# A hybrid decoder layer with 32 experts on one core: layer norm and router computed with tokens on partitions while the projection runs

## The chip, the cores and the metric

One NeuronCore of a Trainium2 chip runs the whole program. The metric is the device time in microseconds of one execution. The kernel before takes 1475.55 us, the median of three runs (1474.75 to 1479.38).

## The reference

One decoder layer in fp32 for 288 tokens: 256 of a prompt and 32 of a sample group (8 sequences of 4). It has three sub-layers, each followed by `x <- LayerNorm(2**0.25 * x + sublayer(x))`: self-attention in two head groups, cross-attention into 256 memory tokens, and a mixture of experts:

```python
logits = x @ w_router + b_router                     # (288, 32)
top_val, top_e = top_k(logits, 4); gates = softmax(top_val)
# each token goes through its 4 experts, of 32:
gate, up = split(x_i @ w_gu[e] + b_gu[e])            # (1024 -> 2 x 1024)
act = (clip(up, -7, 7) + 1) * min(gate, 7) * sigmoid(1.702 * min(gate, 7))
y_i = act @ w_down[e] + b_down[e]                    # (1024 -> 1024)
out[token] += gate_weight * y_i
```

An expert's weights are 12 MB (8 MB of `w_gu`, 4 MB of `w_down`); the 32 experts have 384 MB, all of which is read.

## The kernel before

Each engine has its own written-out program; semaphores order them. Until the router, activations lie transposed: 1024 features as 8 blocks of 128 partitions (`KB = 8`), 288 tokens along the free axis.

**Weights.** SyncE (SP) issues all the weight loads. `ring` in SBUF has 12 slots of 1 MB, `area` has 4 more at its end. The first 6 slots (`EARLY`) take the items of the front part in the order of `plan_items()`; an item waits until the item 6 places before it has been used (`item_used`). The other slots hold activations of the front part at that time. An expert is 12 chunks of 1 MB: 8 of `w_gu` and 4 of `w_down`. Chunk i goes to slot i mod 16. The first 16 chunks (expert 0, and four of expert 1) are prefetched: chunk 6 after the first output projection, chunks 0 to 5 as the last six items are used, chunks 7 to 9 when the last block of the projection `y2` has been read, 12 to 15 behind them in the queue (they also wait for `bias_split`, VectorE's split of the expert biases into three bf16 parts), 10 and 11 after `x2_used`. Chunk 16 and all later ones wait in `slot_free` until the chunk 16 places before has been used in the last pass over its expert.

**Around the change.** The cross-attention ends with 8 blocks of sample keys and 8 of sample values (`mk`, `mv`), then the output projection `y2` with the four items `w_mo` (L517, `project_T`: for each of 8 feature blocks 8 matmuls of 128x128 by 288 tokens). VectorE adds the residual (L1997). The layer norm works in the transposed layout: TensorE sums over partitions with a matrix of 1/1024 for mean (L766) and variance (L774), VectorE subtracts, multiplies by 1/sigma and gamma (L2003, L2013, L2017), ScalarE squares, takes the root and adds beta (L1587, L1578, L1597). Then TensorE computes the logits (L917), and turns them and the tokens to rows (L507 is every transpose). Tokens are kept as three bf16 parts `tokn` whose sum is the fp32 value; ScalarE, VectorE and GpSimd split them (L1372, L2104, L439). VectorE finds the top 4 with their indices (L2122 to L2138), TensorE ranks the tokens of each expert (L940), and VectorE computes places and numbers of passes (L2143 to L2159).

**Expert passes.** A pass takes 64 seats or 32 of one expert. GpSimd builds the 0/1 matrix `pick` (L1312) and the gate matrix `gpick` (L1323). TensorE gathers (L977: 72 bf16 matmuls, 3 parts by 3 token chunks by 8 feature blocks), adds the bias (L1002) and `w_gu` (L1009), scatters the pass before (L965, L968), turns activations and gates (L1020, L1024), gathers for the next pass, and multiplies by `w_down` (L1036 for 64 seats, L1040 for 32). VectorE and ScalarE do the SwiGLU and the additions to `acc`. There are 35 passes for the 32 experts. In the end comes the third layer norm, with tokens on partitions.

## Time and profile before

| | us |
|---|---|
| median of 3 runs | 1475.55 |
| the profiled execution's own time | 1476.61 |
| its span, first to last instruction | 1474.8 |
| TensorE / VectorE / ScalarE / GpSimd busy | 1291.9 / 383.9 / 249.8 / 203.2 |
| last projection matmul of `y2` ends | 460.35 |
| first expert's first matmul (bias) starts | 503.73 |
| last `w_down` chunk has landed | 1449.72 |

The span is the time from the first to the last instruction; the execution's own time has 1.8 us more. The granted TensorE clock has a mean of 0.96 of the full 2.4 GHz. Times in the rows below are from the start of the span. Every fp32 matmul stands twice in the counts of instructions of TensorE.

### The profile page before, as it was taken

What the parts mean: (1) busy time and instruction counts of PE and PEld (TensorE: products, weight loads), DVE (VectorE), ACT (ScalarE), POOL (GpSimd) and SP (SyncE); (2) the same over time, 40 slices, a digit from 0 to 9 for tenths busy, and PEclk for the clock granted to TensorE, in tenths of its full rate; (3) what the DMA queues carried; (4) which work ended last, traced back from release to release, by engine and by line L of the source; (5) the groups of instructions that cost most, each with busy time, mean ns of one, the idle gap of its engine ahead of it and who ended that gap; (6) DMA issues with size and microseconds to landing.
All of it is one profiled execution on the core that took longest, in us unless ns stands there. A gap on an engine that the chain in (4) does not pass through costs nothing.

```text
span 1474.8 us, 26693 instructions
## 1 busy us (share of the span) xinstructions
PE 1291.9 (88%) x9989; PEld 660.1 (45%) x9989; DVE 383.9 (26%) x768; ACT 249.8 (17%) x565; POOL 203.2 (14%) x426
## 2 busy tenths in 40 slices
PE   7997888999888599998888998887999878899984
PEld 5786655777655343343232443332344223244431
DVE  2115453223342631121121211211122111222116
ACT  1134354021312310010010010100011000011102
POOL 2000000000011311121121121211121111121202
PEclk9999799999999899999999999999999999999997
DMA  8326158433497499999999999999999999999994
GB/s 293 114 90 232 58 196 286 150 104 125 171 321 300 185 405 415 418 416 417 416 416 411 393 417 415 417 417 418 382 416 417 418 417 416 415 381 416 417 416 161
DMA packets 117182, 482.33 MB, mean 327 GB/s; under 512 B 7962, under 2 KB 40898, under 8 KB 84098
## 3 DMA queue, kind: packets, MB, share of 16 engines
q1 hardware_dynamic: 115378, 475.30, 81.3%
q0 software_dynamic: 1664, 5.53, 1.1%
q8 instruction: 76, 1.25, 0.3%
q10 hardware_dynamic: 48, 0.13, 0.0%
q14 instruction: 16, 0.13, 0.0%
HBM read 475.29 MB, written 5.64 MB: 326 GB/s over the span
## 4 chain that ended last, share of the span: by engine, by line
PE 49%; SPq 19%; DMA 19%; DVE 6%; issue 5%; ACT 2%; POOL 0%; DVEq 0%; ACTq 0%; POOLq 0%; PEldq 0%
PE bank L517 13%; PE bank L1009 12%; DMA area<-in_w_gu 10%; SPq L1105 9%; SPq L1107 9%; DMA ring<-in_w_gu 6%; PE bank L1036 6%; PE bank L526 4%; PE bank L507 3%; PE bank L977 2%; DMA area<-in_w_down 2%; PE bank L831 1%; ACT area L1372 1%; DMA ring<-in_w_mo 1%; PE bank L1040 1%
## 5 line engine op out<-in xcount | busy, mean ns | idle before, releaser
L1009 PE MATMUL bank<-ring,area 128*32 128x256 f32 (+1 forms) x2304 | 317.6, 505 | 59.5 <-DMA ring<-in_w_gu 59.2
L1009 PEld LDWEIGHTS bank<-ring,area 128*32 128x32 f32 (+1 forms) x2304 | 106.8, 128 | 256.5 <-issue 123.4
L2242 DVE TENSOR_SCALAR area<-bank 128x512 f32<-128x512 f32 (+1 forms) x35 | 20.5, 585 | 752.3 <-PE bank L1009 752.3
L1372 ACT ACTIVATE area<-bank 128x512 f32<-128x512 f32 (+7 forms) x306 | 129.9, 446 | 422.6 <-PE bank L1036 136.9
L517 PE MATMUL bank<-ring 128*128 128x288 f32 x640 | 162.0, 411 | 7.9 <-PE bank L517 4.3
L517 PEld LDWEIGHTS bank<-ring 128*128 128x128 f32 x640 | 121.3, 192 | 46.6 <-issue 13.1
L1036 PE MATMUL bank<-ring,area 128*64 128x512 f32 x640 | 141.7, 595 | 0.0
L1009 PE MATMUL bank<-area 128*32 128x256 f32 (+1 forms) x832 | 115.6, 481 | 19.8 <-DMA area<-in_w_gu 19.5
L2229 DVE TENSOR_TENSOR area<-area,bank 128x512 f32<-128x512 f32 (+1 forms) x180 | 110.4, 678 | 9.8 <-PE bank L965 9.8
L1716 ACT ACTIVATE area<-area 128x512 f32<-128x512 f32 (+1 forms) x35 | 19.0, 544 | 524.7 <-DVE area L2242 524.7
L1317 POOL COPY area<-area 128x3 f32 x35 | 6.5, 187 | 682.8 <-PE bank L1024 681.7
L977 PE MATMUL bank<-area 128*128 128x64 bf16 x2592 | 83.5, 194 | 9.9 <-POOLq L1314 8.6
L977 PEld LDWEIGHTS bank<-area 128*128 128x128 bf16 x2592 | 79.3, 99 | 12.8 <-POOLq L1314 8.7
L1323 POOL TENSOR_SCALAR area<-area 128x128 f32<-128x128 f32 x105 | 83.0, 800 | 7.5 <-POOL area L1318 7.5
L1036 PEld LDWEIGHTS bank<-ring,area 128*64 128x64 f32 x640 | 44.2, 137 | 81.0 <-issue 79.9
L1009 PEld LDWEIGHTS bank<-area 128*32 128x32 f32 (+1 forms) x832 | 38.2, 122 | 93.1 <-DMA area<-in_w_gu 45.4
L965 PE MATMUL bank<-area 64*128 64x512 f32 x288 | 73.8, 632 | 0.9 <-ACT area L1372 0.9
L507 PE MATMUL bank<-consts,ring 128*128 128x128 f32 (+2 forms) x344 | 44.0, 281 | 11.8 <-DMA ring<-in_x_prompt 7.2
L1779 DVE COPY area<-bank 128x512 f32<-128x512 f32 (+3 forms) x55 | 34.4, 631 | 49.9 <-PE bank L507 29.2
L507 PEld LDWEIGHTS bank<-consts,ring 128*128 128x128 f32 (+2 forms) x344 | 38.4, 142 | 18.9 <-issue 15.2
L1312 POOL TENSOR_SCALAR area<-area 128x64 bf16<-128x64 f32 x105 | 45.1, 448 | 7.5 <-POOL area L1307 7.5
L965 PEld LDWEIGHTS bank<-area 64*128 64x128 f32 x288 | 25.6, 192 | 43.6 <-issue 43.6
(215 smaller groups left out, 1005.3 us busy)
## 6 DMA issues: line engine op xcount, KB each, us to landing
ring<-in_w_gu SPq DMA_DIRECT2D x192, 1024.0 KB, 19.3
ring<-in_w_down SPq DMA_DIRECT2D x96, 1024.0 KB, 24.4
area<-in_w_gu SPq DMA_DIRECT2D x64, 1024.0 KB, 20.6
area<-in_w_down SPq DMA_DIRECT2D x32, 1024.0 KB, 20.5
ring<-in_w_in SPq DMA_DIRECT2D x12, 1024.0 KB, 9.8
ring<-in_w_mkv SPq DMA_DIRECT2D x8, 1024.0 KB, 10.7
ring<-in_cache_k SPq DMA_DIRECT2D x16, 512.0 KB, 5.1
ring<-in_cache_v SPq DMA_DIRECT2D x16, 512.0 KB, 5.6
```

The source lines that it names most:

```text
L507: last = pe.transpose(ps[0:cols, at:at + rows], src, C("ident", 0, rows, rows))
L517: last = pe.matmul(ps[:, 0:n], w[:, k, col:col + P], src[:, k, 0:n], start=(k == 0), stop=(k == KB - 1))
L526: last = pe.matmul(ps[0:r, 0:256], src[:, k, a:a + r], w[:, k, :], start=(k == 0), stop=(k == KB - 1))
L965: pe.matmul(bank[COMB_BANK[2 * c + h]][:, :], selT[rows, P * c:P * c + P], y_s[rows, :], start=True, stop=True).then_inc(comb, 1)
L977: last = pe.matmul(bank[0][:, CAP * m:CAP * m + CAP], tokn[:, part, c, P * m:P * m + P], pick[:, c, :], start=(c == 0 and part == 0), stop ...
L1009: last = pe.matmul(bank[1 + j][kind * t:kind * t + kind, 0:width], xgT[:, k, 0:kind], w[:, D * j + width * t:D * j + width * t + width], s ...
L1036: last = pe.matmul(bank[4][64 * h:64 * h + 64, :], actT[:, f % 4, 64 * (f // 4):64 * (f // 4) + 64], w[:, r, 512 * h:512 * h + 512], start ...
L1105: sp.dma_start(dst, gu_src(e, j)).then_inc(s, 16)
L1107: sp.dma_start(dst.rearrange("p (r n) -> p r n", r=2), dn_src(e, j - KB)).then_inc(s, 16)
L1323: pool.tensor_scalar(gpick[:, c, :], slots_now, rcol[:, c:c + 1], gcol[:, c:c + 1], ALU.is_equal, ALU.mult).then_inc(pool_step, 1)
L1372: return act.activation(out, in_, ACT.Copy, scale=scale)
L2229: dve.tensor_tensor(a, a, ps, ALU.add).then_inc(added, 1)
```

## The change

- The residual, the statistics and the router run during the projection `y2`, with tokens on partitions. For each feature block m, VectorE adds the residual as soon as the block is full; in the middle of the next block TensorE turns it (two 128x128 transposes and a 32-row matmul with the identity) into banks 3 to 7, and VectorE takes `bn_stats` of it. The sample tokens go to two groups of 32 partitions.
- The logits come from the raw residual: `raw_logits` multiplies it by `wr`, in four column groups. Layer norm is folded into the router's weights and bias: gamma * w_router less its mean over the features (`wr`), and b_router plus the sum of beta * w_router (`crow`). GpSimd makes the products and four-step sums (8 operations) behind the copies of L1251; TensorE sums over partitions in a new bank fill `("router",)` between `mem_score(1)` and the turning of `mk` block 0; VectorE subtracts behind `mem_front(1)`.
- A mask of the top 4 comes from `match_replace` on the logits (the four highest are replaced by a marker), not from indices.
- Tokens are kept as fp32 `z = (y - mean) / sigma`, not as three bf16 parts. A pass gathers with 6 fp32 matmuls of 512 columns; ScalarE copies the seats out, TensorE turns them with 4 transposes in the middle of the `w_down` matmuls, VectorE multiplies by gamma and adds beta (2 operations of 128x512). The first pass has its own `pick`, made by VectorE.
- `acc` is set to alpha * LN(y) by VectorE behind the first seats. `ln2_g` and `ln2_b` are also loaded as full rows on all partitions, by two loads of 512 KB on GpSimd's queue, ahead of those of `b_gu`. The bias row is broadcast to all partitions. The loads of chunks 12 to 15 move ahead of 7 to 9 in SP's queue. The bias matmuls move behind chunk 3 of `w_gu`.

The core of the diff (declarations, the final norm's views and the semaphores are cut):

```diff
@@ tensor engine @@
             mem_score(0)
             mem_score(1)
+            pe.wait_ge(router_sums, 8)
+            ps, full = open_fill(("router",))
+            for i, one in enumerate(("one1024", "one")):
+                last = pe.matmul(ps[:, NE * i:NE * i + NE], C(one), wsum[:, i, :], start=True, stop=True)
+            last.then_inc(full, 1)
             turn_keys(0, "mk")
...
-            for i in range(4):
-                w = arrived(("w", "mo", i))
-                for h in range(2):
-                    project_T(("y2", 2 * i + h), w, P * h, oT, T)
-                used()
-            mean_fill(1, "y2")
-            var_fill(1)
+            def turn_y2(m):
+                cols, h = slice(P * (m // 2), P * (m // 2) + P), m % 2
+                pe.wait_ge(y2_read, m + 1)
+                if m >= 2:
+                    pe.wait_ge(stats_read, m - 1)
+                for c in range(2):
+                    pe.transpose(bank[4 + 2 * c + h][:, cols], yT[:, m, P * c:P * c + P], C("ident"))
+                pe.matmul(bank[3][NS * h:NS * h + NS, cols], yT[:, m, NPT:T], C("ident"), start=True, stop=True).then_inc(y2_turned, 1)
+            def raw_logits(blocks):
+                for m in blocks:
+                    last = pe.matmul(bank[2][NE * (m % 4):NE * (m % 4) + NE, 0:T], wr[:, m, :], yT[:, m, :], start=(m < 4), stop=(m >= 4))
+                return last
+            for m in range(KB):
+                if m % 2 == 0:
+                    w = arrived(("w", "mo", m // 2))
+                if m >= 2:
+                    pe.wait_ge(y2_read, m - 1)
+                for k in range(KB):
+                    if k == 4 and m:
+                        turn_y2(m - 1)
+                        if m == 4:
+                            raw_logits(range(4))
+                        if m == 7:
+                            raw_logits(range(4, 7))
+                    last = pe.matmul(bank[m % 2][:, 0:T], w[:, k, P * (m % 2):P * (m % 2) + P], oT[:, k, :], start=(k == 0), stop=(k == KB - 1))
+                last.then_inc(y2_full, 1)
...
-            def gather(n):
-                pe.wait_ge(sel_ready, n + 1)
-                for m in range(KB):
-                    for c in range(3):
-                        for part in range(3):
-                            last = pe.matmul(bank[0][:, CAP * m:CAP * m + CAP], tokn[:, part, c, P * m:P * m + P], pick[:, c, :], ...)
+            def gather():
+                for c in range(3):
+                    for h in range(2):
+                        if c < 2:
+                            token, rows = pick[:, c, :], z[:, c, 512 * h:512 * h + 512]
+                        else:
+                            token, rows = pick[0:64, 2 + h, :], z2
+                        last = pe.matmul(bank[0][64 * h:64 * h + 64, :], token, rows, start=(c == 0), stop=(c == 2))
+                return last
@@ sync engine @@
-            for m in range(KB):
-                await_read(sp, ("y2", m))
+            sp.wait_ge(bias_split, 1)
+            for i in range(RING, ALL):
+                chunk(1, i)
+            sp.wait_ge(y2_read, KB)
             sp.wait_ge(mqx_done, 1)
             for i in range(EARLY + 1, EARLY + 4):
                 chunk(0, i)
-            sp.wait_ge(bias_split, 1)
-            for i in range(RING, ALL):
-                chunk(1, i)
@@ gpsimd @@
+            for i, (to, at) in enumerate(((wr, 24), (w_router, 32))):
+                pool.tensor_tensor(to, w_router, by_feature(at), ALU.mult).then_inc(router_sums, 1)
+                ... (three more additions, of 128, 64 and 32 columns, each waiting for the one before)
             await_fill(pool, ("mst", 1))
+            for i, name in enumerate(("ln2_g", "ln2_b")):
+                pool.dma_start(ln2[:, i, :], A[name].broadcast_to([P, D])).then_inc(ln2_in, 16)
@@ vector engine @@
             copy(bgu[64:96, :], bgu_r[64:96, :]).then_inc(bias_split, 1)
-            add_residual("y2", 1, x1T)
-            layer_norm(1, 24, None)
...
+            dve.wait_ge(stored, 16 * 2)
+            step(dve.memset(mv, 1.0))
+            def block_stats(m):
+                cols, h = slice(P * (m // 2), P * (m // 2) + P), m % 2
+                dve.wait_ge(y2_turned, m + 1)
+                for c in range(2):
+                    step(dve.bn_stats(stats[:, c, m, :], bank[4 + 2 * c + h][:, cols]))
+                step(dve.bn_stats(stats[tail[h], 2, m // 2, :], bank[3][tail[h], cols]))
+            for m in range(KB):
+                dve.wait_ge(y2_full, m + 1)
+                dve.scalar_tensor_tensor(yT[:, m, :], x1T[:, m, :], ALPHA, bank[m % 2][:, 0:T], ALU.mult, ALU.add).then_inc(y2_read, 1)
+                if m:
+                    block_stats(m - 1)
...
+            def seats_scale(n):
+                dve.wait_ge(seats_turned, n + 1)
+                dve.tensor_tensor(xgT, bank[0][:, :].rearrange("p (k s) -> p k s", k=KB), by_seat(24), ALU.mult).then_inc(seats_scaled, 1)
+                dve.wait_ge(seats_scaled, n + 1)
+                dve.tensor_tensor(xgT, xgT, by_seat(32), ALU.add).then_inc(xg_ready, 1)
```

## Rows read from the trace of the kernel before

**Rows 1.** The page, 40 equal slices of the span: GB/s that the DMA engines moved.
```profile
GB/s 293 114 90 232 58 196 286 150 104 125 171 321 300 185 405 415 418 416 417 416 416 411 393 417 415 417 417 418 382 416 417 418 417 416 415 381 416 417 416 161
```

**Rows 2.** Windows: length, PE, PEld, DVE, ACT, POOL busy, PEclk, DMA share, GB/s.
```profile
450.00:460.00 10.00, 9.70 (x41) 7.26 (x39) 0.91 (x2) 0.00 (x0) 0.00 (x0) 1.00 0.29 107
...
490.00:500.00 10.00, 2.21 (x42) 2.21 (x43) 9.43 (x28) 2.29 (x4) 5.21 (x8) 0.50 0.16 65
...
505.00:510.00 5.00, 5.00 (x26) 1.67 (x24) 1.32 (x3) 0.00 (x0) 1.68 (x5) 1.00 0.54 197
...
530.00:535.00 5.00, 5.00 (x28) 1.78 (x26) 0.00 (x0) 0.60 (x1) 0.00 (x0) 1.00 0.97 349
...
810.00:815.00 5.00, 5.00 (x28) 1.72 (x24) 0.00 (x0) 0.54 (x1) 0.00 (x0) 1.00 0.69 257
...
1300.00:1305.00 5.00, 5.00 (x28) 1.78 (x26) 0.00 (x0) 0.60 (x1) 0.00 (x0) 1.00 0.57 208
```

**Rows 3.** Chain that ended last, by time: start us, us, what.
```profile
413.20 12.30 DMA ring<-in_w_mo
...
425.74 9.70 PE bank L517 x32
...
435.74 8.01 PE bank L517 x32
...
452.34 8.01 PE bank L517 x32
...
504.35 13.76 PE bank L1009 x64
...
532.05 8.15 PE bank L1009 x37
...
1425.23 24.49 DMA area<-in_w_down
```

**Rows 4.** Timeline of SP's first issues of the stream: start, length, what.
```profile
506.12 3.76 SPq L1105 DMA_DIRECT2D ring<-in_w_gu  x3
```

**Rows 5.** Timeline of the cross-attention: TensorE, VectorE and GpSimd.
```profile
353.94 1.24 POOL L1251 COPY area<-ring 128x32 f32<-128x32 f32 x8 [114.53 <-ACT ring L1372]
354.40 3.69 PE L803 MATMUL bank<-area,ring 128*128 128x256 f32 x16 [1.07 <-ACT ring L1372]
...
414.09 1.47 POOL L1258 DMA_DIRECT2D area<-in_b_gu  x3 [58.90 <-PE bank L507]
...
423.60 1.22 DVE L2085 CAST area<-area 96x2048 bf16<-96x2048 f32 x1
...
433.24 0.46 DVE L1997 SCALAR_TENSOR_TENSOR ring<-ring,bank 128x288 f32<-128x288 f32 x1
433.28 0.53 POOL L1192 MEMSET area<- 128x512 f32 x1 [8.32 <-DMA out_mem_k_prompt<-area]
```

**Rows 6.** Groups of GpSimd additions by form: busy us, mean ns.
```profile
L1353 POOL TENSOR_TENSOR area<-area,ring 128x512 f32<-128x512 f32 x1 | 1.7, 1657 | 0.1
...
L1351 POOL TENSOR_TENSOR area<-area,ring 128x512 f32<-128x512 f32 x1 | 1.3, 1262 | 2.0 <-ACT area L1755 2.0
```

**Rows 7.** TensorE: transposes, logits, a pass's gather and down (timeline; the first from the chain).
```profile
376.00 1.76 PE bank L507 x16
...
408.88 1.92 PE L852 MATMUL bank<-ring,area 128*32 128x512 f32 x16 [0.53 <-ACT area L1372]
...
474.38 5.73 PE L917 MATMUL bank<-ring,area 128*32 128x288 f32 x16 [3.85 <-ACT ring L1597]
...
483.77 0.37 DVE L2122 MAX8 area<-area 128x8 f32<-128x32 f32 x3
...
800.52 2.27 PE L977 MATMUL bank<-area 128*128 128x64 bf16 x72
...
802.72 7.09 PE L1036 MATMUL bank<-ring,area 128*64 128x512 f32 x32
```

**Rows 8.** A window in the first block of the projection, columns as in rows 2.
```profile
428.00:430.00 2.00, 2.00 (x6) 1.43 (x5) 1.94 (x3) 0.00 (x0) 0.00 (x0) 0.50 1.07 387
```

More of the change, by code:

```diff
@@ L941, in _ @@
[L941 to L951 removed]
+            for c in range(2):
+                for j in range(2):
+                    await_read(pe, ("mko", c, j))
@@ new lines, in _ @@
+            last.then_inc(logits_done, 1)
+            pe.wait_ge(zeroed, 18)
+            pe.wait_ge(route_ready, 1)
+            rank = bank[1]
+            pe.matmul(rank[:, 0:NE], tri16, mask16[:, 0, :], start=True, stop=True)
+            pe.matmul(rank[:, NE:2 * NE], one16, mask16[:, 0, :], start=True, stop=False)
+            pe.matmul(rank[:, NE:2 * NE], tri16, mask16[:, 1, :], start=False, stop=True)
+            for d in range(2):
+                pe.matmul(rank[0:2 * NS, 2 * NE:3 * NE], one16[:, 0:2 * NS], mask16[:, d, :], start=(d == 0), stop=False)
@@ L2148, in _ @@
+            settle()
+            for c in range(4):
+                r = P if c < 2 else 64
+                last = dve.tensor_scalar(pick[0:r, c, :], C("iota", 1, 1 + CAP, r), rankm[0:r, c, 0:1], None, ALU.is_equal)
+            last.then_inc(first_pick, 1)
+            step(copy(tokens_of, ps[0:1, 3 * NE:4 * NE]))
+            step(dve.tensor_scalar(halves_of, ps[0:1, 3 * NE:4 * NE], 1.0 / NARROW, None, ALU.mult))
             settle()
@@ L2300, in _ @@
             for h in range(2):
[L2301 removed]
+                step(copy(acc_end[:, 512 * h:512 * h + 512], acc2[32 * h:32 * h + 32, :]))
             final_scale(1)
```

428 lines of the change are left out of this document (222 added, 206 removed).

## The prediction

> **What bounds the kernel now.** I read the page's slices first. From slice 15 on the DMA engines move about 416 GB/s until the end, and before that the rate goes up and down [rows 1]. So the program has two halves: a front part bounded by TensorE and its partners, and a stream of expert weights bounded by the DMA. What an engine does in a pass is free as long as the stream doesn't wait for it, and what counts is when the stream starts.
>
> The windows show the seam. In 450 to 460 us the DMA moves 107 GB/s, in 490 to 500 us 65: the free slots are full, and SP waits for the first expert chunk to be used [rows 2]. SP issues chunk 16 at 506.12 [rows 4]; 197 GB/s in 505 to 510 us are 0.99 MB, at 416 GB/s 2.4 us, so bytes flow from 507.6, 1.5 us after the issue. Behind it come 368 chunks, the last of which lands at 1425.23 + 24.49 = 1449.7 [rows 3]. The tail of the last pass and the third layer norm is 25.1 us to the end of the span, and isn't changed in its amount.
>
> The stream has a few holes in which it waits for TensorE: 349 GB/s in 530 to 535 us is (416 - 349) x 5 / 416 = 0.8 us. In 810 to 815 us 257 GB/s is 1.9 us, in 1300 to 1305 us 208 is 2.5; these two are the first and the last of three such holes [rows 2]. They are where an expert has a second pass: the ring holds 16 chunks, 12 of them this expert's, and none comes free in the first pass.
>
> In the chain by time the front part is a row of TensorE's projections. The one break is at 413.20: TensorE waits 12.30 us (with work of its own until about 423) for the first `w_mo` item, then the four items take 9.70, 8.01, 8.01 and 8.01 us with 0.29 between, until 452.34 + 8.01 = 460.35 [rows 3]. So the end follows from three moments: the start of the projection S (425.74), its end E (460.35), and the moment when the stream flows on behind the prefetched chunks (507.6).
>
> **The change, part by part.**
>
> *Router weights folded.* GpSimd's copies end at 353.94 + 1.24 = 355.2 [rows 5]. Then come 8 operations, of 256, 128, 64 and 32 columns twice. An addition of 512 columns takes 1.26 to 1.66 us [rows 6], a copy of 32 columns about 0.15 [rows 5]; so 0.68, 0.39, 0.25 and 0.17, twice is 3.0, with 8 waits of 0.1 it is 3.8: done at 359.0. TensorE's scores end at 354.40 + 3.69 = 358.1 [rows 5], so it waits 0.9 and adds 0.2 for two matmuls; behind it stand the turning of the keys and the whole cross-attention. VectorE's two operations stand behind the same wait, ahead of the division of the first head, and cost up to 0.5 beside it. I take 1.3 us on the path. Bounds: 0.3 (GpSimd is early enough) and 4 (the sums take twice my price).
>
> A word on this from the Trainium skill, GPSIMD Engine Reference, section Specifications: GpSimd's way to SBUF is shared with VectorE and they contend when VectorE has two SBUF inputs. The two additions of one size differ by 1.3 times [rows 6]; by that the sums would take 5.0 us and the forecast be 1.2 us later.
>
> *Two loads of ln2 rows, 1 MB.* They are issued right where `b_gu` is issued now, at 414.09 [rows 5], that is while the first `w_mo` item is what TensorE will wait for [rows 3]. The DMA is at its limit there, so I charge the megabyte at 416 GB/s: 2.5 us. Nothing at least (they slip into gaps), 8.3 at most: the one load or store on this queue whose end shows, the key output, let GpSimd wait 8.32 us for 1 MB [rows 5]. I take 2.5, since SP's own loads share the engines with it. S = 425.74 + 1.3 + 2.5 = 429.5.
>
> *The residual, now inside the projection.* VectorE's split of the biases (from 423.60) ends at 433.2, and only then comes the first residual, though its block is full by 430; GpSimd's wait for the key output ends at 433.28 too [rows 5]. Before, nobody needed that residual. Now TensorE needs it in the middle of block 1, at S + 4.85 + 2.4 = 436.8. Both releases shift with S and with the loads, to about 437.2, then memset and residual 0.6: 437.8. TensorE stands 1.0 us (0 to 3). Afterwards VectorE has 4 us per block for 0.46 us of residual and three small statistics, and doesn't hold it.
>
> *Turning and raw logits inside the projection.* A transpose takes 0.11 (16 in 1.76) [rows 7]; two and a matmul of 128 columns about 0.45, seven of them 3.2 us. The logits before took 5.73 for 8 matmuls that waited for ScalarE, at least 0.48 each; now the four column groups can run side by side, as the 8 matmuls of 512 columns by 32 do in 1.92 us, 0.24 each [rows 7]. I take 1.1 for seven, 3.4 if they go in series. E = 429.5 + (460.35 - 425.74 = 34.6) + 3.2 + 1.1 + 1.0 = 469.4, 9.0 us later than before.
>
> Here a rule of the Trainium skill speaks against the change. The granted clock is 0.50 in 428 to 430 us, 1.2 GHz [rows 8], after TensorE had waited for `w_mo`, and the first item took 9.70 - 8.01 = 1.7 us more [rows 3]. TensorE: Matmul & The Clock Gate, section What's actually happening: the throttled clock is the default, and only activity releases it. By it a longer wait for `w_mo` and a stand in block 1 could pay those 1.7 us twice; the forecast would be 1.7 us later.
>
> *From E to the stream.* Gone are mean, variance, normalising, turning and splitting the tokens. At E ten chunks of the prefetch are still to be issued: 5, 12 to 15, 7 to 9, 10 and 11 (the last two when the last block is turned, under 2 us later). At 1.0486 MB / 0.416 = 2.52 us each they keep the DMA busy to 469.4 + 0.1 + 1.5 + 25.2 = 496.2. The stream flows on without a hole if chunk 16 is issued by 494.7, 25.3 us after E. What lies in between: residual 0.5, turning and last logits 1.0, statistics and root 2.0, about 12 small operations for logits, maxima and mask (three maxima take 0.37 [rows 7]) 2.0, rank 0.6, ranks and first `pick` 1.0, gather 2.7 (below), copy, four transposes and two scalings 2.5, the first chunk 1.7, 16 hand-offs of 0.1: 15.6 us as an estimate, 5 more with TensorE at half clock as in 490 to 500 us [rows 2]. So the DMA hides it, with 4 to 10 us to spare; this cover would be gone with fewer chunks outstanding. Filling `acc` and the expert order also stand there on VectorE, about 15 us, beside the first expert's 13.76 us of `w_gu` [rows 3].
>
> The stream flows on at 496.2 instead of 507.6: 11.4 us earlier. The hole at 530 us goes too, since TensorE is then ahead of the DMA: 0.8.
>
> *In each pass.* The gather of 72 matmuls took 2.27. The six new ones are 64 columns wide, as the 16 of the down step that take 7.09, 0.44 each: 2.66. With four transposes (0.44) a pass has 0.83 us more on TensorE. That is covered: a 64-seat pass takes 27.7 us of TensorE (504.35 to 532.05 [rows 3]) while its 12 chunks take 12 x 2.52 = 30.2 of DMA. VectorE's two scalings (1.4 us) end before the down step does. Only the three second passes pay: 3 x 0.83 = 2.5 us.
>
> **Sum.** -11.4 - 0.8 + 2.5 = -9.7 us. The profiled execution took 1476.61 (span 1474.8 and 1.8 around it), which gives 1466.9; the median of the runs is 1.1 lower: 1466.
>
> **Rivals.**
> *The front pays nothing* (for: GpSimd's sums are small, the loads may find gaps at 410; against: the DMA is full from 412 on): S at 426.1 moves E and the stream 3.4 us forward: 1462.
>
> *The bias split holds the projection.* If the ln2 loads take the 8.3 us of the key output and `b_gu` queues behind them on GpSimd's queue, the split ends 5.8 us later, the first residual with it, and E: 1472. For: the same queue, 8.32 in its one row. Against: `b_gu`'s loads before came in time.
>
> *The router chain is not short* (slower). From 460.35 to the issue at 506.12 it took 45.8 us. If fp32 gather, scalings, hand-offs, a cold TensorE and waits on ScalarE's copies kept it so long, chunk 16 would go out at 515.2: +9.1 + 2.5, 1487. It costs from 25.3 us on, and the change is slower from 35. Against: over 20 of the 45.8 us were layer norm and token splitting, which have gone.
>
> *It doesn't do what it says*: TensorE falls behind the stream in 64-seat experts, at more than 2.5 us added per pass; at 3 us the second passes alone give back 9 us instead of 2.5: 1472 or a little more. Against: 0.83.
>
> **Chances.** Forecast 0.63 (alone 1462 to 1470), free front 0.14, late split 0.13, slower chain 0.06, slow passes 0.04. What a measurement can't tell from no change is 4.4 us: faster 0.8, same 0.12, slower 0.08. The range takes in the free front with 2 us and the late split with 1: 1460 to 1473.
>
> **What would show it.** The first L517 row of the projection at 429 to 430, its end at 468 to 471, with a wait for VectorE's residual in the first item. GpSimd's eight operations ending near 359. SP's issue of chunk 16 before 495, and no window under 400 GB/s from E + 2 to 800 us. The first w_gu matmul 13 to 20 us after E. The holes at the second passes 0.8 us longer each. The last `w_down` landing at 1440. The forecast is wrong if E is beyond 474, or the DMA rests between E and the stream.

## The result and the profile after

The changed kernel takes 1471.87 us (median of 16 runs, 1465.25 to 1475.48), the one before 1475.9 (16 runs): ratio 0.9973, 95% interval 0.9962 to 0.9985. That is 4.0 us less, where 9.7 were forecast. Its profiled execution took 1475.48, with a span of 1473.7.

This execution is the slowest of the 16, so its absolute times mislead. Part of what separates executions lies ahead of everything that the change touches: GpSimd's eight copies of the sample queries start at 353.94 before [rows 5], at 354.93 here, and between 350.36 and 356.47 over the executions below in which nothing ahead of them was changed (348.16 to 356.56 over all; e3, e5, e6, e9 and e13 put GpSimd's sums ahead of them). I call this start M and count from it.

From the page after (row as in [rows 1]): the stream starts in the same slice, and slice 15 is fuller.

```profile
GB/s 287 120 90 217 73 187 284 162 90 140 150 315 200 417 416 418 417 415 415 417 418 383 398 416 417 417 418 416 379 397 418 418 417 415 417 354 410 418 415 144
```

The chain that ended last, by time (columns as in [rows 3]), of the kernel after:

```profile
418.08 11.70 DMA area<-in_b_gu
429.80 1.23 DVE area L2134
...
439.86 0.47 DVE ring L2162
440.37 0.44 PE bank L932 x2
...
446.32 4.08 PE bank L953 x16
450.39 0.22 PE bank L932 x2
450.61 0.34 PE bank L933 x2
...
471.53 2.15 PE bank L953 x8
...
482.47 4.71 PE bank L1013 x12
...
1411.13 24.64 DMA ring<-in_w_gu
1435.81 1.94 PE bank L1050 x16
1437.74 3.71 PE bank L999 x8
...
1443.40 2.87 PE bank L1013 x12
...
1448.71 1.90 PE bank L1089 x16
```

L953 is the projection (L517 in [rows 3]), L932 and L933 turn a block of y2, L1013 is the gather, L999 the scatter of the pass before. The projection ends at 471.53 + 2.15 = 473.7. The chain runs through `b_gu`, its split and the residual at 439.86. At the end it goes from a `w_gu` chunk through TensorE's last pass; before, it went through the last `w_down` chunk [rows 3].

The timeline of the same kernel (start, length, what; idle time and its releaser in brackets):

```profile
354.93 1.25 POOL L1305 COPY area<-ring 128x32 f32<-128x32 f32 x8 [32.84 <-ACT ring L1443]
356.23 0.61 POOL L1316 TENSOR_TENSOR ring<-area,vec 128x256 f32<-128x256 f32 x1
...
359.80 0.25 POOL L1322 TENSOR_TENSOR area<-ring 128x32 f32<-128x32 f32 x1
360.11 0.63 PE L890 MATMUL bank<-area,consts 128*128 128x32 f32 x4 [1.02 <-POOL area L1322]
...
431.61 7.68 PE L953 MATMUL bank<-ring 128*128 128x288 f32 x24 [7.22 <-DMA ring<-in_w_mo]
...
440.37 0.44 PE L932 MATMUL bank<-consts,ring 128*128 128x128 f32 x2 [1.08 <-DVE ring L2162]
...
493.42 5.48 SPq L1157 DMA_DIRECT2D ring<-in_w_gu  x4
...
787.25 1.99 PE L999 MATMUL bank<-area 64*128 64x512 f32 x8
...
791.56 2.94 PE L1013 MATMUL bank<-area 128*64 128x512 f32 x12
794.44 3.65 PE L1085 MATMUL bank<-ring,area 128*64 128x512 f32 x16
798.02 0.66 PE L1020 MATMUL bank<-consts,area 128*128 128x128 f32 x4
...
811.46 5.57 SPq L1159 DMA_DIRECT2D area<-in_w_down  x4
816.36 1.99 PE L999 MATMUL bank<-area 64*128 64x512 f32 x8
825.67 9.83 SPq L1157 DMA_DIRECT2D ring<-in_w_gu  x8
```

SP issues chunk 16 at 493.42 (506.12 before, [rows 4]), 19.7 us after the end of the projection. A pass of 64 seats runs from its first scatter matmul (L999) at 787.25 to the next one's at 816.36, 29.1 us.

And its windows (columns as in [rows 2]):

```profile
428.00:430.00 2.00, 0.00 (x0) 0.00 (x0) 0.20 (x1) 0.00 (x0) 0.00 (x0) 0.51 1.09 299
430.00:432.00 2.00, 0.39 (x1) 0.42 (x2) 1.97 (x2) 0.00 (x0) 0.00 (x0) 0.50 1.07 409
...
436.00:438.00 2.00, 2.00 (x10) 1.58 (x9) 1.97 (x2) 0.00 (x0) 1.76 (x7) 1.00 1.10 349
...
480.00:490.00 10.00, 6.61 (x28) 2.38 (x28) 5.42 (x25) 4.93 (x12) 2.21 (x6) 0.67 1.02 427
...
800.00:805.00 5.00, 5.00 (x26) 1.67 (x24) 0.13 (x1) 0.60 (x1) 0.00 (x0) 1.00 0.66 277
805.00:810.00 5.00, 5.00 (x28) 1.81 (x26) 0.00 (x0) 0.00 (x0) 0.00 (x0) 1.00 0.96 311
...
825.00:830.00 5.00, 5.00 (x28) 1.74 (x26) 1.38 (x2) 0.00 (x0) 2.09 (x6) 1.00 0.93 338
830.00:835.00 5.00, 5.00 (x80) 2.52 (x80) 0.00 (x0) 0.60 (x1) 0.00 (x0) 1.00 0.98 351
```

The DMA doesn't rest behind the projection (427 GB/s in 480 to 490 us), and the hole of 530 us is gone. A hole is a stretch in which the stream of weights runs below its 416 GB/s. But at each expert with a second pass there are now two holes: one at 800 to 810 as before, and one at 825 to 835, where the kernel before ran at full rate. Together they are 4.65 us at this expert, 4.95 and 6.31 at the other two; before 2.58, 3.15 and 3.19.

One table for all runs. S is the first projection matmul, E its end, "16" SP's issue of chunk 16. Holes are the sum of (416 - GB/s) x 5 / 416 over all 5-us windows from 510 to 1435 us (windows above 416 count against it). Tail is the time from the landing of the last `w_down` chunk to the end of the span. The ratio is to the kernel before, timed beside it on the same chip (its medians there: 1474.8 to 1476.3). e0_after_again is the changed kernel, unaltered, once more; its profiled execution is called the second one below. For e7, 4.4 us of its holes are the window of 510 to 515 us, in which its chunk 16 is only just issued.

```
run                      us (runs)     ratio (95%)              M       S-M    E-M    16-M   holes  tail  span-M
before                   1475.9 (16)   -                        353.94  71.8   106.4  152.2   9.2   25.1  1120.9
after                    1471.87 (16)  0.9973 (0.9962-0.9985)   354.93  76.7   118.7  138.5  14.2   27.7  1118.8
e0_after_again           1470.77 (12)  0.9973 (0.9962-0.9984)   350.36  75.8   118.2  137.9  12.5   26.8  1115.6
e1_ln2_late              1467.66 (6)   0.9951 (0.9932-0.9969)   351.42  73.6   115.0  134.9  13.0   26.5  1113.1
e2_split_between         1471.37 (8)   0.9963 (0.9950-0.9976)   355.62  77.7   119.8  137.8  13.9   24.8  1116.4
e3_fold_early            1471.57 (12)  0.9966 (0.9954-0.9978)   353.93  76.9   118.7  138.7  13.5   26.7  1116.8
e4_short_passes          1463.36 (6)   0.9911 (0.9897-0.9926)   355.6   77.1   118.9  138.6   6.0   24.2  1106.8
e5_three                 1468.14 (10)  0.9952 (0.9931-0.9973)   348.16  75.2   116.4  137.7  12.7   27.6  1114.7
e6_prefetch              1465.39 (6)   0.9930 (0.9908-0.9951)   355.54  73.1   114.0  135.3  17.7   26.7  1113.4
e7_before_loads          1480.46 (10)  1.0022 (1.0008-1.0037)   355.19  76.2   111.0  157.7  14.5   25.1  1127.5
e8_before_long_pass      1487.1 (5)    1.0083 (1.0068-1.0098)   352.65  73.3   106.2  150.3  14.7   26.4  1126.4
e8b_before_long_pass     1489.63 (6)   1.0083 (1.0066-1.0099)   356.0   72.7   105.6  149.7  16.0   26.7  1127.5
e9_bgu_late              1463.32 (6)   0.9927 (0.9911-0.9944)   350.94  70.7   113.6  133.9  14.3   25.3  1110.3
e9b_bgu_late             1468.41 (8)   0.9949 (0.9924-0.9974)   356.56  70.8   113.5  134.9  16.8   24.8  1110.1
e10_prefetch_only        1469.56 (9)   0.9968 (0.9953-0.9982)   352.39  77.3   118.9  139.0  17.2   25.4  1115.1
e11_no_turn              1467.07 (6)   0.9945 (0.9924-0.9966)   351.84  76.5   118.7  138.4  10.1   25.5  1112.7
e12_after_gather_split   1469.19 (8)   0.9948 (0.9929-0.9968)   356.47  76.1   118.6  138.5   8.1   28.0  1112.4
e13_best_gather_split    1461.71 (6)   0.9895 (0.9879-0.9912)   355.8   70.8   113.5  134.9  12.6   26.8  1107.0
```

### The profile page after: what moved, and what is told of

The parts are those of the page before. It is cut to its first block, busy times and chain, and to the rows that moved or that the text cites. A ratio compares the mean times of both kernels' runs of the same rounds, so it can differ in the third digit from the quotient of the medians.

```text
span 1473.7 us, 22843 instructions
## 1 busy us (share of the span) xinstructions
PE 1325.3 (90%) x7958; PEld 621.3 (42%) x7958; DVE 438.0 (30%) x862; ACT 237.8 (16%) x537; POOL 218.8 (15%) x468
## 3 DMA queue, kind: packets, MB, share of 16 engines
q8 instruction: 62, 1.02, 0.3%
## 4 chain that ended last, share of the span: by engine, by line
PE 54%; SPq 19%; DMA 14%; DVE 7%; issue 4%; ACT 2%; POOL 0%; DVEq 0%; ACTq 0%; POOLq 0%
PE bank L1050 14%; PE bank L532 11%; SPq L1157 9%; SPq L1159 9%; DMA area<-in_w_gu 7%; DMA ring<-in_w_gu 6%; PE bank L1085 6%; PE bank L541 4%; PE bank L1013 4%; PE bank L522 3%; PE bank L953 2%; PE bank L1089 2%; PE bank L846 1%; PE bank L999 1%; DMA area<-in_b_gu 1%
## 5 line engine op out<-in xcount | busy, mean ns | idle before, releaser
L1050 PE MATMUL bank<-ring,area 128*32 128x256 f32 (+1 forms) x2304 | 307.6, 489 | 47.0 <-DMA ring<-in_w_gu 45.4
L1443 ACT ACTIVATE area<-bank 128x512 f32<-128x512 f32 (+4 forms) x295 | 124.3, 441 | 518.7 <-PE bank L1085 153.6
L532 PE MATMUL bank<-ring 128*128 128x288 f32 x512 | 131.0, 414 | 4.2 <-PE bank L532 3.4
L1050 PE MATMUL bank<-area 128*32 128x256 f32 (+1 forms) x832 | 114.4, 481 | 11.4 <-DMA area<-in_w_gu 11.1
L532 PEld LDWEIGHTS bank<-ring 128*128 128x128 f32 x512 | 98.0, 193 | 35.5 <-issue 7.9
L1013 PE MATMUL bank<-area 128*64 128x512 f32 (+1 forms) x432 | 107.7, 616 | 2.8 <-DVE area L2202 1.5
L1385 POOL COPY area<-area 96x64 bf16 x35 | 8.2, 234 | 662.5 <-PE bank L1072 662.2
L999 PE MATMUL bank<-area 64*128 64x512 f32 x288 | 79.1, 671 | 1.0 <-ACT area L1443 1.0
L1085 PEld LDWEIGHTS bank<-ring,area 128*64 128x64 f32 x640 | 42.4, 136 | 88.1 <-issue 88.1
L2236 DVE TENSOR_TENSOR area<-bank,vec 128x512 f32<-128x512 f32 x36 | 24.9, 692 | 177.2 <-PE bank L1020 177.2
L1381 POOL TENSOR_SCALAR area<-area 64x64 f32<-64x64 f32 (+1 forms) x140 | 62.6, 465 | 7.5 <-POOL area L1375 7.5
L1825 DVE COPY area<-bank 128x512 f32<-128x512 f32 (+3 forms) x55 | 34.4, 631 | 49.7 <-PE bank L522 29.1
L1013 PEld LDWEIGHTS bank<-area 128*64 128x64 f32 (+1 forms) x432 | 25.1, 136 | 56.7 <-issue 56.1
L999 PEld LDWEIGHTS bank<-area 64*128 64x128 f32 x288 | 27.3, 204 | 46.5 <-issue 46.5
```

What stands on the lines that cost most here:

```text
L532: last = pe.matmul(ps[:, 0:n], w[:, k, col:col + P], src[:, k, 0:n], start=(k == 0), stop=(k == KB - 1))
L999: pe.matmul(bank[COMB_BANK[2 * c + h]][:, :], selT[rows, P * c:P * c + P], y_s[rows, :], start=True, stop=True).then_inc(comb, 1)
L1013: last = pe.matmul(bank[0][64 * h:64 * h + 64, :], token, rows, start=(c == 0), stop=(c == 2))
L1050: last = pe.matmul(bank[1 + j][kind * t:kind * t + kind, 0:width], xgT[:, k, 0:kind], w[:, D * j + width * t:D * j + width * t + width], s ...
L1085: last = pe.matmul(bank[4][64 * h:64 * h + 64, :], actT[:, f % 4, 64 * (f // 4):64 * (f // 4) + 64], w[:, r, 512 * h:512 * h + 512], start ...
L1381: pool.tensor_scalar(pick[0:r, c, :], slots_now[0:r, 0:CAP], rcol[0:r, c:c + 1], None, ALU.is_equal).then_inc(pool_step, 1)
```

## The experiments

The theory after the result: the front works as forecast, but the loads cost more than bandwidth, and a second pass pays for a longer pass twice. The rival: the front costs through other things (the bias split, the fold).

### What the front costs

**e1_ln2_late**: the two loads of ln2 rows behind those of `b_down`.

```diff
-            for i, name in enumerate(("ln2_g", "ln2_b")):      # ahead of b_gu
-                pool.dma_start(ln2[:, i, :], A[name].broadcast_to([P, D])).then_inc(ln2_in, 16)
...
                 pool.dma_start(y_s[64 * h:64 * h + NE, :], A["b_down"]...).then_inc(late_in, 16)
+            for i, name in enumerate(("ln2_g", "ln2_b")):
+                pool.dma_start(ln2[:, i, :], A[name].broadcast_to([P, D])).then_inc(ln2_in, 16)
```

> The changed kernel with the two loads of the ln2 rows (1 MB) issued behind those of b_down instead of ahead of b_gu. My theory: these loads delay the first w_mo item by 4.3 us (it landed at 431.6 instead of 425.7, of which 1.6 is the later cross-attention) and b_gu with it; here the projection starts near 427.3, ends near 469.4 instead of 473.7, and the time falls by 4 us against the changed kernel. Rival one, the bias split alone holds the projection: it would end at 435 instead of 439.7 and give the same end with a wait of 2 us or more in block 1. Rival two, the stream of expert weights is limited later, by the passes: the end of the projection moves, the time by less than 1.5 us.

Measured: S - M 73.6 against 76.7 and 75.8 in the two executions of the kernel after, E - M 115.0 against 118.7 and 118.2, and 1467.66 us.

**e7_before_loads**: the kernel before with two loads of 512 KB more at this place. Beside them GpSimd takes over two waits of the changed kernel ahead of the loads, and ScalarE waits for them behind the logits; the edit shows the loads alone.

```diff
+            for i, name in enumerate(("ln2_g", "ln2_b")):
+                pool.dma_start(area[:, 5632 + D * i:5632 + D * i + D], A[name].broadcast_to([P, D])).then_inc(extra_in, 16)
```

> The kernel before with two loads of 512 KB added at the place where the changed kernel has those of the ln2 rows, into a region that is free at that time; nothing uses them. My theory: the first w_mo item lands 4 us later (429.7 instead of 425.5), the projection ends near 464.5, and the time rises by 4 us against before. By my forecast's price it would be 2.5 us, by the rival that they slip into gaps 0.

Measured: S - M 76.2 against 71.8 and E - M 111.0 against 106.4, so 4.4 and 4.6 us for one megabyte; the medians differ by 4.2 (1480.46 and 1476.29). Its span - M is 6.6 above before, but this is the slowest of its ten executions. TensorE's timeline shows where:

```profile
431.39 9.86 PE L518 MATMUL bank<-ring 128*128 128x288 f32 x32 [6.83 <-DMA ring<-in_w_mo]
```

TensorE stands idle for the first `w_mo` item for 6.83 us. In the kernel before the same row has 2.78; the 12.30 us in [rows 3] are the item's load on the chain, beside which TensorE still worked, and that load is 16.68 here.

One execution of the kernel before is a weak yardstick for S. Those of e8 and e8b have the same front up to here, and in them TensorE waits 3.06 and 2.43 us for the last memory values and then not for `w_mo` at all; the granted clock was 0.50 in 420 to 422 us of e8, behind that wait, and 1.00 from 424 on, so that the first item takes 8.00 us and not 9.70:

```profile
425.96 8.00 PE L517 MATMUL bank<-ring 128*128 128x288 f32 x32 [1.07 <-DVE ring L431]
```

So S - M of the front before is 71.8, 73.3 and 72.7, but E - M is 106.4, 106.2 and 105.6. Against all three the loads of e7 cost 2.9 to 4.4 us at S and 4.6 to 5.4 at E. In the changed kernel moving them gives back 2.2 to 3.1 us in S - M and 3.2 to 3.7 in E - M.

**e2_split_between**: VectorE's bias split in five parts between blocks 0 to 4 of the projection.

```diff
-            dve.wait_ge(bias_in, 16 * 3)
-            step(copy(bgu[:, :], bgu_f[:, :]))
...
+                for i, block_at in enumerate((0, 1, 2, 3, 4)):
+                    if block_at == m:
+                        split_part(i)
```

> The changed kernel with the five steps of the bias split put between the feature blocks 0 to 4 of the projection, behind the statistics, so that the first residual doesn't wait for them. If the late split held the projection (the rival of the prediction), its end moves by up to 6 us. My theory after the trace: TensorE stood only 1.1 us for the first residual at 440.4, because w_mo was late too; the end of the projection moves by 1.1 us to 472.6 and the time by 1 us, which the timing hardly shows.

Measured: no gain that the runs can tell (1471.37). The stall of TensorE in block 1 goes, but the start of the projection stays where it was (S - M 77.7), and its end is no earlier (E - M 119.8). VectorE's timeline and the chain's first step in this run:

```profile
435.00 0.06 DVE L2149 MEMSET area<- 128x6 f32 x1 [9.19 <-DMA out_mem_k_prompt<-area]
...
440.79 1.22 DVE L2137 CAST area<-area 96x2048 bf16<-96x2048 f32 x1
```

```profile
415.50 17.73 DMA ring<-in_w_mo
...
433.36 8.96 PE bank L953 x24
```

With the split away, the key output is what ends VectorE's wait, at 435.0, and the projection waits for `w_mo` until 433.36.

**e3_fold_early**: GpSimd's eight sums behind the load of the router weights.

```diff
             pool.dma_start(brow, A["b_router"].broadcast_to([P, NE])).then_inc(router_in, 16)
+            def by_feature(at):                # the whole fold, moved up
+                return vec[:, at:at + KB].unsqueeze(2).broadcast_to([P, KB, NE])
```

> The changed kernel with the eight GpSimd operations on the router's weights moved ahead of the copies of the sample queries, behind the load of the router's weights (near 262 us). My theory: TensorE's wait of 2 us at 358.1 to 360.1 goes, everything until the end of the projection comes 1.5 to 2 us earlier (end near 472), and the time falls by 1.5 to 2 us. Rival: the wait for w_mo swallows it, since its load is bound by the DMA; then the end stays at 473.7.

Measured: nothing on the median (1471.57). GpSimd's sums run at 251.93 to 255.77, and TensorE's wait of 1.02 us for them is gone, yet the first pair of sample scores starts 25.10 us after M instead of 25.32 (24.69 before). So the fold costs 0.6 us: 0.2 by GpSimd's wait, and 0.4 that stay, with VectorE's two operations and TensorE's two matmuls; these were not separated. TensorE now waits 0.42 and 0.76 us for VectorE instead.

**e5_three**: e1, e2 and e3 together.

> The changed kernel with all three: ln2 loads late, bias split between the blocks, router weights folded early. By the first runs the loads are worth 7 us of the end of the projection in the profile and 4 us in the medians, the fold 1, the split 1: start of the projection 424 to 425, end 464 to 465, chunk 16 issued near 484.5, time 1465 to 1466. Rival: the three don't add up, since the key output and the last attention matmuls hold the start at 425; then as with the late loads alone, 1467.5.

Measured: 1468.14, as e1 alone. E - M is 116.4, 1.8 to 2.3 earlier than in the kernel after, but 1.4 later than in e1: on its chain stand the last memory values, and TensorE waits 1.75 us in block 1.

**e9_bgu_late**, and again as **e9b_bgu_late**: e5 with the three `b_gu` loads behind the key output as well, the split in blocks 2 to 5, and chunks 12 to 15 ahead of chunk 5.

```diff
-            for part in range(3):
-                pool.dma_start(bgu_f[32 * part:32 * part + 32, :], A["b_gu"][0]).then_inc(bias_in, 16)
...
             pool.dma_start(halves(O["mem_k_prompt"]), mknat).then_inc(stored, 16)
+            for part in range(3):
+                pool.dma_start(bgu_f[32 * part:32 * part + 32, :], A["b_gu"][0]).then_inc(bias_in, 16)
```

> As e6, but the three loads of b_gu (768 KB) are issued behind the store of the memory keys, so that w_mo has the DMA nearly to itself, the split runs in blocks 2 to 5, and chunks 12 to 15 are issued ahead of chunk 5. My theory: w_mo lands 2 to 4 us earlier than in e6, and the time is 1462 to 1463. Rival: the store of the memory keys and the last attention matmuls hold the first residual and the start; then as e6, 1465.

> e9 once more, as the yardstick of e13 on one chip: 1462.5 to 1464.5.

Measured: S - M 70.7 and 70.8, 1.1 and 1.0 under the kernel before: with all five loads of this queue off the place, nothing of the delay of the projection's start is left. E - M is 113.6 and 113.5, since the turns, the logits and a stall (1.94 and 1.78 us) lie inside the projection. span - M 1110.3 and 1110.1 agree, while the medians are 1463.32 and 1468.41; but the two executions of the kernel after differ by 3.2 us in span - M, so neither number alone tells 3 us. The repeat's median lies outside the 1462.5 to 1464.5 expected of it.

### What the passes cost

**e4_short_passes**: a gather without the middle tokens and no turning of the seats.

```diff
-                gather().then_inc(picked, 1)
+                gather((0, 2)).then_inc(picked, 1)
...
-                        turn_seats(n + 1)
+                        pe.wait_ge(seats_ready, n + 2)
+                        pe.sem_inc(seats_turned, 1)
```

> The changed kernel, but in each pass the gather leaves out the middle 128 tokens (2 of its 6 matmuls) and the four transposes of the seats are left out, so the experts compute on wrong rows; a 64-seat pass is 1.6 us shorter on TensorE, about as long as before the change. My theory: the holes in the stream around the three second passes shrink from 14 us in sum to about 9, as before the change, the tail behind the last w_gu chunk by 1 us, and the time falls by 5 to 6 us. Rival: the holes come from something else (SP's issue, the seats' scaling on VectorE, which stays); then they stay at 13 to 14 and the time falls by 1 us at most.

**e11_no_turn**: only the second of these edits.

> The changed kernel without the four transposes of the seats in the passes (the experts compute on stale rows), the gather whole: a 64-seat pass is 0.66 us shorter. With e4 (1.64 us shorter, 7.4 us less time) this gives the price per us of pass: my theory is a steady price of 4 to 5 us of time for 1 us of pass, three second passes, each paid in the pass and in refilling the ring behind it, and the tail; here 2.5 to 3.5 us less than the changed kernel, 1467.5 to 1468.5. Rival: a threshold; nothing for the first 0.7 us, all of it beyond.

**e8_before_long_pass**, and again as **e8b_before_long_pass**: the kernel before with a longer gather.

```diff
-                for m in range(KB):
+                for m in list(range(KB)) + [0, 1, 2, 3, 4]:
```

> The kernel before, with the gather of each pass lengthened: feature blocks 0 to 4 are gathered twice (45 more bf16 matmuls, 1.4 us at full clock), which is what the change adds to a 64-seat pass. My theory: only the second passes and the tail pay, since a 64-seat pass of 29.1 us is still under 30.2 us of DMA. The holes in the stream rise from 9 us by 4 to 5, the tail by 1 to 1.5, the time by 5 to 6 us. By the forecast's own price (three second passes at what a pass gets longer) it would be 4.2; if the passes are covered, under 1.

> The same kernel as e8 once more. If its median of 1487 was of that chip or of few runs, it comes to 1480 to 1482 as the profiled execution did; if the longer pass costs 12 us, it stays at 1486 to 1488.

The gather in e8, from its timeline (2.27 in [rows 7]):

```profile
798.28 3.58 PE L977 MATMUL bank<-area 128*128 128x64 bf16 x117
```

Measured, as a dose: e11 takes 0.7 us from each pass and gains 2.9 us in span - M against e0 (6.1 against the first execution) and 3.7 to 4.8 in the median. e4 takes 1.6 (0.86 of gather, the rest of turning and the gaps around it) and gains 8.8 in span - M against e0 (12.0 against the first), 7.4 to 8.5 in the median. e8 adds 1.3 and loses 5.5 and 6.6 in span - M. All the differences sit in holes (e11 10.1, e4 6.0; e8 14.7 and 16.0 against 9.2) and in the tail. So a microsecond in each pass costs 4 to 5.5 us of kernel here (2.9 / 0.7, 8.8 / 1.6, 5.5 / 1.3), where the forecast had 3. That is the low end: against the first execution it is 7.5 to 8.7, and by the medians 4.6 to 6.9 for e4 and e11. Every one of these is above 3. In its other runs e8 stands 12.3 and 13.6 us above the kernel before (medians), more than twice what its profiled executions show; each profiled one is among the lowest of its runs. What is lost in the others stays open, since no trace shows them.

**e12_after_gather_split**: the kernel after, with one third of the gather ahead of the down step, the other two behind its second part, and the turning one part later. TensorE does the same work.

```diff
-                gather().then_inc(picked, 1)
+                gather((0,))
...
                     if i == 1:
-                        turn_seats(n + 1)
+                        gather((1, 2)).then_inc(picked, 1)
+                    if i == 2:
+                        turn_seats(n + 1)
```

> The changed kernel, but of the six gather matmuls of a pass four (chunks 1 and 2 of the tokens) stand behind the first two w_down chunks, and the turning of the seats behind the third. The pass is as long as before this edit, the places of w_down chunks come free 2 us earlier. My theory: each second pass costs twice, once by its length and once because the next w_down chunk waits for the gather ahead of the down step; the second hole (1.7 us, three of them) goes nearly, the first stays; holes 9 to 10 us in sum instead of 12.5 to 14, time 3 to 4 us less than the changed kernel: 1467 to 1468. Rival: TensorE stands for ScalarE's copy or VectorE's additions, the pass gets 1 us longer, and the time stays or rises.

Its windows:

```profile
805.00:810.00 5.00, 5.00 (x26) 1.70 (x24) 0.00 (x0) 0.00 (x0) 0.00 (x0) 1.00 0.74 270
...
825.00:830.00 5.00, 5.00 (x24) 1.28 (x20) 0.00 (x0) 0.60 (x1) 1.41 (x5) 1.00 1.03 419
830.00:835.00 5.00, 5.00 (x58) 2.36 (x60) 1.39 (x2) 0.60 (x1) 1.03 (x3) 1.00 1.02 418
```

Measured: the second holes are gone (419 and 418 GB/s), holes 14.2 and 12.5 become 8.1, below the kernel before, and the ratio goes from 0.9973 to 0.9948, some 3.7 us (the two intervals just touch). This is the cause of the second hole. In the kernel after, SP has issued the four `w_down` chunks of the next expert, into places that the second pass's `w_gu` step frees, by 811.46 + 5.57 = 817.0. Then it waits until 825.67 for the place of this expert's first `w_down` chunk, which comes free only in the second pass's down step, and the whole gather stands ahead of that step. From the second pass's scatter (816.36) to the issue it is 9.3 us; in e12 it is 7.3 (817.70 to 824.99).

### What the prefetch leaves

**e6_prefetch**: e5 with the split ahead of and in the first blocks, and chunks 12 to 15 issued ahead of chunk 4. **e10_prefetch_only**: the kernel after with that order of issues alone.

```diff
             for i in range(EARLY):
+                if i == 4:
+                    sp.wait_ge(bias_split, 1)
+                    for j in range(RING, ALL):
+                        chunk(1, j)
...
-            sp.wait_ge(bias_split, 1)
-            for i in range(RING, ALL):
-                chunk(1, i)
```

> As e5, with two steps of the split ahead of the first residual and the rest in blocks 0 to 2, and chunks 12 to 15 issued ahead of chunk 4 in SP's queue, so that they load while the projection runs, where the DMA was idle (105 GB/s from 460 to 470 us). My theory: behind the end of the projection (465) only 6 chunks stay, 15 us; now the router chain (about 20 us to the issue of chunk 16) ends last, the stream flows on at about 486.5 instead of 492: 5 us less than e5, 1460 to 1461. Rival: the loads share the DMA with w_mo and hold the projection, or TensorE, now 16 chunks behind, makes the holes larger; then no gain over e5.

> The changed kernel with one edit: chunks 12 to 15 are issued ahead of chunk 4 (in the projection, behind the bias split) and not behind chunk 5. My theory: the stream flows on when the router chain lets chunk 16 go, 21 us after the end of the projection instead of 27, and the time falls by 4 to 5 us against the changed kernel, 1466 to 1467, less 1.5 for a hole near 515 us, as in e6. Rival: the holes at the second passes grow as TensorE lags more; then 1 us or nothing.

e10 by its windows:

```profile
505.00:510.00 5.00, 2.61 (x14) 0.77 (x10) 3.63 (x6) 0.84 (x2) 0.00 (x0) 1.00 1.03 419
510.00:515.00 5.00, 4.94 (x23) 1.46 (x23) 2.12 (x4) 1.59 (x5) 2.76 (x5) 1.00 0.79 314
515.00:520.00 5.00, 5.00 (x26) 1.77 (x24) 1.39 (x2) 0.00 (x0) 2.08 (x6) 1.00 0.79 252
520.00:525.00 5.00, 5.00 (x26) 1.72 (x24) 0.00 (x0) 0.60 (x1) 0.00 (x0) 1.00 0.96 367
```

Measured: e10 fills the slow slots during the projection and gets nothing for it (1469.56, 0.9968): the bytes come back as a hole of 3.8 us at 510 to 525. TensorE sets the pace there: in 505 to 510 it is busy 2.61 of 5 us, waiting for VectorE between the first expert's steps, and the ring doesn't empty. e6 has a median of 1465.39, but its projection already starts 2.1 us earlier than e5's (S - M 73.1 and 75.2) with the same loads ahead of it, and its holes are 5.1 longer; e10 says that the order of issues by itself brings nothing.

**e13_best_gather_split**: e9 with e12's order of the gather.

> e9 with the edit of e12. The hole near 515 us (1.3 us) is also a wait for the place of a w_down chunk. My theory: 3.5 to 5 us less than e9: 1458.5 to 1460. Rival as in e12: 1463 or more.

Measured: 1461.71 us, ratio 0.9895 (0.9879 to 0.9912), 14 us under the kernel before: the fastest of all, though not the 1458.5 to 1460 that was expected. Its chain by time:

```profile
430.76 3.31 issue
434.06 0.45 DVE ring L2166
...
478.13 5.61 PE bank L1013 x12
```

Two things are still in it. TensorE stands 1.88 us in block 1 for a residual at 434.06; the trace names no releaser, but GpSimd's wait for the key output ends at 434.16, and VectorE waits for the same output. And there is a hole of 3.5 us at 510 to 525.

## Why the prediction was right and wrong

**The front's mechanism: right.** Chunk 16 goes out 19.7 us after E (forecast 15.6, or 20.6 with a cold TensorE; the gather there took 4.71 us at a clock of 0.67), within the 25.3 that ten chunks hide. So the rival "router chain not short" is out: it costs from 25.3 on. There is no hole behind E, so by the forecast's own working the stream flows on at E + 26.8 (496.2 - 469.4), which is M + 145.5: 8.2 us earlier than before (507.6 is M + 153.7), 8.7 in the second execution, where 11.4 were forecast. The landings (issue and time to landing added) bear this out. Chunk 16 lands 6.6 us earlier than before, counted from M (7.3 in the second execution). Chunk 60, behind the place of the hole of 530 us, lands at M + 260.8 instead of M + 270.3: 9.5 earlier (10.0), where 11.4 + 0.8 = 12.2 were forecast.

**"I take 1.3 us on the path" (the fold): 0.6.** The sums were priced right: 3.8 us forecast, 360.05 - 356.23 = 3.8 measured. What was wrong is that TensorE's wait is not all on the path (e3).

**"I charge the megabyte at 416 GB/s: 2.5 us": 2.9 to 5.4** (e7), by which executions and which mark one counts; 4.4 and 4.6 against the profile that the forecast was read from. The loads delay the `w_mo` items by more than their share of bytes. With the fold the errors nearly cancel at S: it is 2.5 to 5.3 us later (S - M 75.8 to 77.1 in the five executions with the front of the kernel after, 71.8 to 73.3 in the three with that of before), forecast 3.8. That S came out right is luck.

**E - S.** Forecast 39.9 (34.6 + 3.2 + 1.1 + 1.0), measured 42.1 and 42.4. Turning takes 0.22 + 0.34 a block, 3.9 for seven instead of 3.2; the raw logits 0.59 x 2 as forecast; the stall 1.08 against 1.0. The rest lies in the projection's own matmuls, which the turns cut into pieces: 8 rows of them (two for each matmul) take 2.15 or 2.18 us where 32 in a row take 8.01. Forecast E was 9.0 us later; counted from M it is 11.8 to 12.3. These 3 us are where the stream's start was over-sized.

**The rival "bias split holds the projection"** shows in the chain: the split ends at 439.7 and the first residual follows at 439.86. Its price was 5.8, it cost 1.08, because `w_mo` was as late as `b_gu`: both wait in the same crowd. e2 takes it away and gains nothing that can be told.

**"Only the three second passes pay: 3 x 0.83 = 2.5 us": this is the step that failed.** The term was mis-sized twice. A pass is longer by 1.4 us (29.1 against 27.7), not by 0.83: 2.94 for the gather where I took 2.66, 0.66 for the turning where I took 0.44, the rest in the gaps between them. And a second pass doesn't pay its length once: I looked at the hole where the ring is full, and not at what stands ahead of the first place that comes free. That the gather delays the first `w_down` place makes the second hole (e12). The holes grew by 5.0 us (3.3 in the second execution), with the hole of 530 gone already in that sum, where the forecast had 2.5 - 0.8 = 1.7.

**The tail, which was not to change in its amount: +2.6** (1.7 in the second execution). The last `w_down` lands at 1446.01, but TensorE is now what ends last. It waits for the last `w_gu` chunk until 1435.81 and ends its work behind it only at 1450.6: the gather and the turning stand there too, and the clock was 0.50 in 1437 to 1440, with 3.71 us for the scatter (L999) that took 1.99 at 787. In the second execution the same scatter took 3.13, in e2 1.99. The last `w_down` chunk, issued at 1422.87, by its line:

```profile
L1159 SPq DMA_DIRECT2D area<-in_w_down x1: 4416/4416/4416, 1422.9 to 1422.9; - x1
...
DMA to landing us min/median/max: 23.1/23.1/23.1
```

**The sum.** From M the last `w_down` lands 4.7 us earlier than before and the tail is 2.6 longer: -2.1, which is what span - M moved by. In the second execution -7.0 + 1.7 = -5.3. So of the 9.5 and 10.0 us that the stream was ahead at chunk 60, it gave back 4.8 and 3.0 until its end. Behind chunk 60 the holes grew by 6.2 and 4.5 (the 5.0 and 3.3, and 1.2 between 525 and 535 us that was ahead of it in the kernel before). Of the difference, 1.1 is that in the kernel before the last chunk landed 3.70 us behind the one ahead of it, and here 2.56, outside the windows of the table. The medians say -4.0 and, beside e0, 1475.6 to 1470.8. So the direction and the mechanism of the gain were right; the stream's lead was over-sized by 2 to 3 us, and holes and tail together were under-sized by 2 to 5.

**The signs that were named.** Chunk 16 before 495 came (493.42), the first w_gu matmul 13 to 20 us behind E too (16.3), and so did a stream without a window under 400 GB/s up to 800; E within 474 came barely (473.7). The others missed by what the terms above say: GpSimd's sums end at 360.05 and not near 359, S is 431.61 and not 429 to 430, the last `w_down` landed at 1446.0 and not at 1440, and the holes at the second passes grew by 2.1, 1.8 and 3.1 us instead of 0.8.

**The clock.** The granted clock was 0.51 and 0.50 in 428 to 432 us, when TensorE had waited 7.22 us for `w_mo`, and 1.00 from 436 on; the first 24 rows of matmuls took 7.68 us, where 16 take 4.08 and 8 take 2.15 later on. The stall of 1.08 us in block 1 didn't bring the clock down a second time. The rule of the Trainium skill (TensorE: Matmul & The Clock Gate, What's actually happening), that full speed has to be earned by activity, agrees with the first payment; the second one that I had drawn from it didn't come in this kernel. It did come in three others. Where the projection starts without a wait for `w_mo`, the stall in block 1 is longer: behind 1.94 us (e9), 1.78 (e9b) and 1.88 (e13) the granted clock was 0.50, and the next 8 rows took 3.52, 3.37 and 3.64 us instead of 2.21. Behind the 1.75 us of e5 it stayed at 1.00, so stalls of nearly one length went either way. e13:

```profile
434.56 0.44 PE L932 MATMUL bank<-consts,ring 128*128 128x128 f32 x2 [1.88 <-DVE ring L2166]
...
436.00:438.00 2.00, 2.00 (x6) 1.43 (x5) 0.00 (x0) 0.00 (x0) 1.83 (x6) 0.50 0.98 245
```

On the Trainium skill, GPSIMD Engine Reference, Specifications: the sums took their forecast 3.8 us and not 5.0. This says nothing on the contention with VectorE that this section of the Trainium skill names for two SBUF inputs: between 356.23 and 360.05 VectorE ran a scalar operation out of PSUM, reductions and small operations, none of them with two such inputs.

## What to carry to other kernels

Ask of each stream what place it waits for next, and which instructions stand ahead of the one that frees it: here a move of two thirds of the gather behind the second part of the down step took away the holes that the longer gather had made. Where an engine is hidden "on average", price the few passes in which it isn't, once for their length and once for each wait of the issuing queue. Count profiled executions from a mark ahead of the change, since the untouched front alone varied by 6 us, and take more than one of them: a row of one execution can rest on a wait that the next one hasn't.

## What the hardware showed that I had not expected

- One megabyte in two loads beside the `w_mo` loads delayed the end of the projection by 4.6 to 5.4 us (e7), about twice its length at 416 GB/s. Which property of the loads does this (their rows, their queue) was not tested.
- The stall in block 1 was followed by a granted clock of 0.50 in e9, e9b and e13, which cost the next 8 rows 1.2 to 1.4 us; in the kernel after and in e5 it wasn't.
- The gather's six fp32 matmuls took 0.49 us each at full clock (12 rows in 2.94), where those of the down step with the same shape take 0.44 to 0.46; four transposes of 128 columns took 0.66, where 16 in a row took 1.76 [rows 7].
- Profiled executions of one kernel can be a poor guide to its median: the changed kernel's was its slowest of 16, e8's the lowest of 5.
